# Half-column loads at launch, sample banks in turn, and sample and layernorm work at other places in a two-layer decoder step

## The edit

1. Launch: the first input comes in half columns (8 for rows 0 to 511, the parameters, 8 for rows 512 to 1023), and TensorE starts on three tiles as the first half's columns are normalised. The sample's first norm moves into the `m` tiles, in passes 0 and 2.
2. The sample's `m` tiles run together behind the fourth `m` tile, so that all four units are freed there. The sums for the spatial gate's bias run behind `d` instead of behind `cv`.
3. The sample's convolution products of GpSimd get two buffers; its sums and its layernorm move from behind the `u` tiles and the short convolution into both of them.
4. The sample columns of the gates and of `up` alternate between banks 6 and 7; the key and value tiles take a bank of the rotation; attention's turns (`pt`) take bank 7.
5. `x` tiles wait for one head column at a time; the turns and scores within them stand one tile earlier. The first three `up` tiles go chunk by chunk.
6. Pass ends: half of the next input's columns load before the sample's store; the first half's final norm writes to another buffer (`MRf`), which is stored from there, so that pass 3's copies don't wait at that place.

```diff
-            ones_sample("pe_n0", "act_n0", 0, 1)
             ones_half("pe_n0", "act_n0", "act_n0", 0, 1, 0)
-            ones_half("pe_n0", "act_n0", "act_n0", 0, 1, 1)
...
+                    begun = 3
+                    for h in range(2):
+                        if h:
+                            ones_half("pe_n0", "act_n0", "act_n0", 0, 1, 1)
+                        for kc in range(8):
+                            w.wait_ge(*E.at("dve_n0", "h", 1, h, kc))
+                            for ps, ws, a, name, c in first:
+                                ins = pe.matmul(ps[:, h, :], tile(ws, a * 8 + kc), HB[:, kc, hs(h)], start=(kc == 0), stop=(kc == 7))
...
                     if p == 0:
-                        if c:
-                            sample_m(c - 1)
+                        if c == 1:
+                            if q:
+                                ones_sample("pe1", "act1", 1, 1)
+                            else:
+                                ones_sample("pe_n0", "act_n0", 0, 1)
...
-                    sample_m(3)
+                    for c in range(4):
+                        sample_m(c)
...
-                if p == 0:
-                    ps = fixed(7, (q, "lS"), (V, "lS"))
...
+                    if p == 0 and i == 7:
+                        ps = single((q, "lS"), (V, "lS"))
...
-                            fixed(6, (q, "gS", o), (V, "gyS", o))
+                            fixed(6 + o % 2, (q, "gS", o), (V, "gyS", o))
...
-                        ps = fixed(7, (q, "kv", o), (A, "kv", o))
+                        ps = single((q, "kv", o), (A, "kv", o))
...
-                    single((q, "pt", t), (A, "pt", t))
+                    fixed(7, (q, "pt", t), (A, "pt", t))
...
-                w.wait_ge(*E.at(A, "o", 0, 7))
                 for o in range(8):
-                    proj1("x", 0, o, MB, (V, "x", 0, o))
-                    if o in (1, 3):
+                    proj1("x", 0, o, MB, (V, "x", 0, o), ready=lambda kc: (A, "o", 0, kc))
+                    if o in (0, 2):
                         scores(6 + o // 2)
-                    if o in (2, 4, 5, 7):
-                        turn(4 + (2, 4, 5, 7).index(o))
+                    if o in (1, 3, 4, 6):
+                        turn(4 + (1, 3, 4, 6).index(o))
...
-                        fixed(6, (q, "upS", u // 4), (A, "upS", u // 4))
+                        fixed(6 + (u // 4) % 2, (q, "upS", u // 4), (A, "upS", u // 4))
...
-        CTMP = MRf[:, 0:1984].rearrange("p (n k) -> p n k", k=31)
+        CTMP = [MRf[:, o:o + 1984].rearrange("p (n k) -> p n k", k=31) for o in (0, 0, 8192, 8192)]
...
-                    if p == 0 and c < 3:
-                        sample_conv(c + 1)
+                    if p == 0 and c == 1:
+                        sample_conv(1)
...
-                if p == 0:
-                    w.wait_ge(*E.at(V, "l3S"))
-                    rsqrt(STS[:, 1, :], 64, G, "l4S").then_inc(*E.up(G, "l4S"))
+                    if p == 0 and i == 3:
+                        w.wait_ge(*E.at(V, "l3S"))
+                        rsqrt(STS[:, 1, :], 64, G, "l4S").then_inc(*E.up(G, "l4S"))
...
-            columns(0, ZC, "d_zc")
+            for h in range(2):
+                for c in range(8):
+                    sp.dma_start(out=ZC[:, c, hs(h)], in_=xpT[:, c, hs(h)]).then_inc(*E.up(f"d_z{'cb'[h]}{c}", 0, by=16))
+                if h == 0:
+                    sp.dma_start(out=PPt[:], in_=pp_d).then_inc(*E.up("d_pp1", "in", by=16))
...
-                            sp.dma_start(out=o_yp[:, c, h * 512:(h + 1) * 512], in_=X[:, c, hs(h)]).then_inc(*E.up("d_y", 5, by=16))
-                    w.wait_ge(*E.at("d_y", 5))
+                            sp.dma_start(out=o_yp[:, c, h * 512:(h + 1) * 512], in_=MRf[:, c * 1024 + h * 512:c * 1024 + (h + 1) * 512]).then_inc(*E.up("d_y", 5, by=16))
```

More of the change, by code:

```diff
@@ L423, in sample_m @@
                     free("m", c)
+                begun = 0
                 if q == 0:
-                    w.wait_ge(*E.at("dve_n0", "h", 1, 1, 7))
+                    begun = 3
+                    first = []
+                    for i in range(3):
+                        name = "zv" if i % 2 else "zg"
+                        first.append((pair((q, name, i // 2), (V, "u", i // 2) if i % 2 else (A, "sg", i // 2)), wt("m", i // 2), i % 2, name, i // 2))
+                    for h in range(2):
[5 more added lines that the diff above has]
+                                ins = pe.matmul(ps[:, h, :], tile(ws, a * 8 + kc), HB[:, kc, hs(h)], start=(kc == 0), stop=(kc == 7))
+                                if h and kc == 7:
+                                    ins.then_inc(*E.up(P, name, c))
                 else:
@@ L430, in tensor_program @@
                     ws = wt("m", c)
-                    both(pair((q, "zg", c), (A, "sg", c)), lambda kc: tile(ws, kc), hb, 8).then_inc(*E.up(P, "zg", c))
-                    both(pair((q, "zv", c), (V, "u", c)), lambda kc: tile(ws, 8 + kc), hb, 8).then_inc(*E.up(P, "zv", c))
+                    if 2 * c >= begun:
+                        both(pair((q, "zg", c), (A, "sg", c)), lambda kc: tile(ws, kc), hb, 8).then_inc(*E.up(P, "zg", c))
+                    if 2 * c + 1 >= begun:
+                        both(pair((q, "zv", c), (V, "u", c)), lambda kc: tile(ws, 8 + kc), hb, 8).then_inc(*E.up(P, "zv", c))
                     if p == 0:
-                        if c:
-                            sample_m(c - 1)
+                        if c == 1:
[3 more added lines that the diff above has]
+                                ones_sample("pe_n0", "act_n0", 0, 1)
                     else:
@@ L461, in tensor_program @@
                         vs(4 + i)
+                if q == 0:
+                    w.wait_ge(*E.at("dve_pro", "ws"))
+                    for l_ in range(NL):
+                        ps = single(("rs", l_), ("dve_pro", "bias", l_))
+                        pe.matmul(ps, ONE, WST[:, l_, :, :], start=True, stop=True).then_inc(*E.up("pe_pro", "rs", l_))
+                    ps = single(("rsS",), ("dve_pro", "biasS"))
+                    for l_ in range(NL):
+                        ins = pe.matmul(ps[:, l_ * 256:(l_ + 1) * 256], ONE[0:64, :], WSS[:, l_, :, :], start=True, stop=True)
+                    ins.then_inc(*E.up("pe_pro", "rsS"))
                 w0, w1 = wt("v", 0), wt("v", 1)
@@ L564, in tensor_program @@
                     E.mark(P, "bS", i)
+                    if p == 0 and i == 7:
+                        ps = single((q, "lS"), (V, "lS"))
+                        w.wait_ge(*E.at(A, "cvS"))
+                        for a_ in range(2):
+                            for c_ in range(4):
+                                ins = pe.matmul(ps[:, a_ * 64:(a_ + 1) * 64], ONES[:, 1, :], SB1[:, a_ * 256 + c_ * 64:a_ * 256 + (c_ + 1) * 64], start=(c_ == 0), stop=(c_ == 3))
+                        ins.then_inc(*E.up(P, "lS"))
                     if i % 2:
@@ L580, in tensor_program @@
                         if p == 0 and k == 0:
-                            fixed(6, (q, "gS", o), (V, "gyS", o))
-                        both(pair((q, "g", o, k), (A, "g", o, k)), lambda kc: tile(gw, (k % 2) * 8 + kc), hb, 8, PS[:, 6, k * 64:(k + 1) * 64] if p == 0 else None, hsm).then_inc(*E.up(P, "g", o, k))
+                            fixed(6 + o % 2, (q, "gS", o), (V, "gyS", o))
+                        both(pair((q, "g", o, k), (A, "g", o, k)), lambda kc: tile(gw, (k % 2) * 8 + kc), hb, 8, PS[:, 6 + o % 2, k * 64:(k + 1) * 64] if p == 0 else None, hsm).then_inc(*E.up(P, "g", o, k))
                         if k == 1:
@@ L587, in tensor_program @@
                         ride = p == 0 and o > 0
-                        ins = both(pair((q, "y", o, k), (V, "gy", o, k)), lambda kc: tile(yw, k * 4 + kc), lambda kc: Y[k][:, kc, :], 4, PS[:, 6, 256 + k * 64:256 + (k + 1) * 64] if ride else None, lambda kc: YS[:, k, kc, :])
+                        ins = both(pair((q, "y", o, k), (V, "gy", o, k)), lambda kc: tile(yw, k * 4 + kc), lambda kc: Y[k][:, kc, :], 4, PS[:, 6 + o % 2, 256 + k * 64:256 + (k + 1) * 64] if ride else None, lambda kc: YS[:, k, kc, :])
                         ins.then_inc(*E.up(P, "y", o, k))
@@ L625, in proj8, with proj1 @@
                         group(ps, lambda kc: tile(ws, (o % 2) * 8 + kc), lambda kc: src[:, kc, hs(h)], 8).then_inc(*E.up(P, kind, h, o))
-                def proj1(kind, h, o, src, release, sample=None, srel=None):
+                def proj1(kind, h, o, src, release, sample=None, srel=None, ready=None):
                     ws = wt(kind, o // 2)
@@ L633, in proj1 @@
                     for kc in range(8):
+                        if ready is not None:
+                            w.wait_ge(*E.at(*ready(kc)))
                         ins = pe.matmul(ps, tile(ws, (o % 2) * 8 + kc), src[:, kc, hs(h)], start=(kc == 0), stop=(kc == 7))
@@ L734, in tensor_program @@
                     u, a = i // 2, i % 2
[L735 to L738, removed]
```

(102 more changed lines are left out.)

85 lines of the change are left out of this document (21 added, 64 removed).

## The program it belongs to

```python
h = rmsnorm(x, g_mix); z = h @ w_in          # columns: A value and gate, B (3), C (u, v), D, 4 merge gates
a = causal_dwconv(a_val * sigmoid(a_gate), width 31)
y_a = silu(layernorm(a, ln_a_g, ln_a_b)) @ w_a_out
y_b = (gb * causal_dwconv(gc * hb, width 3)) @ w_b_out
u, v = split(gelu(uv)); v = layernorm(v)
y_c = chunk_spatial_gate(u, v, w_s, b_s) @ w_c_out      # u * (W_s v + b), chunks of 128 rows
y_d = (per_group(trailing_means(xd, 2/4/8/16) - xd) * scale_d) @ w_d_out
x = x + (g_a*y_a + g_b*y_b + g_c*y_c + g_d*y_d) @ w_mix_out
x = x + attention(rmsnorm(x, g_xattn) @ w_q, mem_k, mem_v) @ w_xo   # 4 heads, 256 memory rows
up = causal_dwconv(rmsnorm(x, g_ffn) @ w_up, width 3); fa, fb = split(up)
x = x + (silu(fa) * fb) @ w_down
```

## Baseline

| | before |
|---|---|
| median of 3 runs | 3135.82 us |
| lowest, highest | 3135.6, 3331.6 us |
| profiled execution's own time | 3135.15 us |
| its span (slowest core; all 3117.2 to 3133.5) | 3133.5 us |
| busy: TensorE, VectorE, ScalarE, GpSimd | 2775.1, 1529.2, 1041.6, 626.5 us |
| granted TensorE clock, cores | 0.959 to 0.962 |

### One profiled run, no edit

How to read it: one execution, slowest core, us unless ns; L and a number is a source line. 1 busy time by engine, 2 the same in 40 slices (tenths; PEclk the granted TensorE clock), 3 DMA queues, 4 the chain that set the end, 5 groups by cost and what they waited for, 6 DMA issues and landing times.

```text
span 3133.5 us, 43918 instructions; the slowest of 8 cores (3117.2 to 3133.5 us)
## 1 busy us (share of the span) xinstructions
PE 2775.1 (89%) x16742; PEld 1335.4 (43%) x17052; DVE 1529.2 (49%) x1716; ACT 1041.6 (33%) x1670; POOL 626.5 (20%) x758
## 2 busy tenths in 40 slices
PE   4868999899999998888897799989997899987887
PEld 2434444344444444333443344444443444443343
DVE  2753335574364444656246333447625444446542
ACT  2332125443242135333123211454433322354331
POOL 1321000243111000355113200004401100003550
PEclk9989999999999999999998899999998999999998
DMA  7645553488778443333673554337759674333341
GB/s 179 130 88 101 91 91 48 75 144 174 162 132 169 78 70 69 58 55 78 162 170 60 117 92 93 55 61 122 131 125 196 113 155 69 60 82 54 54 89 58
DMA packets 96093, 321.97 MB, mean 103 GB/s; under 512 B 12496, under 2 KB 15056, under 8 KB 94864
## 3 DMA queue, kind: packets, MB, share of 16 engines
q0 software_dynamic: 62064, 225.73, 42.8%
q1 hardware_dynamic: 33824, 93.41, 9.5%
HBM read 497.07 MB, written 30.49 MB: 168 GB/s over the span
## 4 chain that ended last, share of the span: by engine, by line
PE 68%; DVE 11%; POOL 6%; issue 6%; ACT 4%; DMA 3%; SPq 1%; DVEq 0%; POOLq 0%; ACTq 0%
PE PS L334 43%; PE PS L803 8%; PE PS L634 7%; DVE WU L1257 3%; DVE WU L1254 3%; PE PS L341 2%; POOL MR L1755 2%; PE PS L349 1%; PE PS L619 1%; POOL KVU L1771 1%; ACT WU L1071 1%; PE PS L336 1%; POOL KVU L1774 1%; DMA WU<-xmid 1%; PE PS L745 1%
## 5 line engine op out<-in xcount | busy, mean ns | idle before, releaser
L334 PE MATMUL PS<-HB,RING 128*128 128x512 bf16 x6285 | 1505.7, 388 | 190.0 <-ACT WU L1155 54.8
L334 PEld LDWEIGHTS PS<-HB,RING 128*128 128x128 bf16 x6464 | 533.9, 99 | 781.1 <-issue 231.9
L1659 POOL DMA_DIRECT2D RING<-wall x364 | 199.0, 549 | 2083.7 <-PE PS L336 648.0
L1254 DVE SCALAR_TENSOR_TENSOR WU<-PS,PP,WU 128x1023 f32<-128x1023 f32 x352 | 450.8, 1281 | 235.2 <-ACT HF L1146 216.1
L1257 DVE TENSOR_TENSOR WU<-PS,WU 128x1024 f32<-128x1024 f32 (+1 forms) x144 | 176.2, 1224 | 477.2 <-PE PS L334 240.3
L1141 ACT ACTIVATE WU<-PS,PP 128x1024 f32<-128x1024 f32 x176 | 211.1, 1203 | 378.9 <-PE PS L336 139.7
L803 PE MATMUL PS<-MR,RING 128*128 128x512 bf16 x1371 | 313.8, 381 | 5.4 <-POOL MR L1755 3.4
L1034 ACT ACTIVATE WU<-PS 128x1024 f32<-128x1024 f32 x128 | 130.9, 1023 | 538.6 <-PE PS L336 281.8
L1257 DVE TENSOR_TENSOR RX<-RX,PS 128x512 f32<-128x512 f32 (+1 forms) x160 | 122.1, 790 | 348.0 <-PE PS L803 129.8
L336 PE MATMUL PS<-HS,RING 128*128 128x64 bf16 x1472 | 288.8, 196 | 0.3
L334 PE MATMUL PS<-MR,RING 128*128 128x512 bf16 x1001 | 244.6, 379 | 1.2
(11 more groups left out here) (239 smaller groups left out, 2466.7 us busy)
## 6 DMA issues: line engine op xcount, KB each, us to landing
RING<-wall POOLq DMA_DIRECT2D x364, 512.0 KB, 6.9
RX<-WU SPq DMA_DIRECT2D x128, 131.5 KB, 7.5
RING<-ckT POOLq DMA_DIRECT2D x32, 512.0 KB, 9.0
RING<-cvN POOLq DMA_DIRECT2D x32, 512.0 KB, 8.9
WU<-xpT SPq DMA_DIRECT2D x16, 512.0 KB, 16.9
RX<-xpT SPq DMA_DIRECT2D x16, 512.0 KB, 11.6
xmid<-RX SPq DMA_DIRECT2D x16, 512.0 KB, 8.4
WU<-xmid SPq DMA_DIRECT2D x16, 512.0 KB, 15.1
```

Source lines behind the costliest of these rows:

```text
L334: ins = pe.matmul(ps[:, h, :], lhs(kc), rhs(kc)[:, hs(h)], start=(kc == 0), stop=(kc == nk - 1))
L1254: return dve.scalar_tensor_tensor(out=out, in0=in0, scalar=scalar, in1=in1, op0=op0, op1=op1)
L1659: pool.dma_start(out=RING[s][:, :], in_=src).then_inc(*E.up(f"w{s}", name, by=16))
```

## Measured

Run time went down by 5.8%.

| | before | after |
|---|---|---|
| undisturbed executions | 3135.5 to 3135.8 us | 2951.75, 2952.94 us |
| profiled execution, span of its slowest core | 3133.5 us | 2950.0 us |
| TensorE busy | 2775.1 us | 2735.1 us |
| granted TensorE clock, cores | 0.959 to 0.962 | 0.981 to 0.983 |

The ratio is 0.9415, with a 95% interval of 0.9388 to 0.9443.

What follows compares the result with a forecast made beforehand. TensorE bounds the kernel, so gains come only from its waits and refused clock: waits of 163.8 us plus 15 us of clock make 179, less 6 for returning waits: 3136 - 173 = 2963 us, range 2900 to 3035.

Steps and rivals of the forecast that it cites:

- The FFN's sample bank: FFN of the prompt's second half: TensorE waits 54.8 us for ScalarE to empty one bank (L1155); two banks remove all.
- clock term: Behind the sample layernorm's wait: clock 0.74 over 40 us, 10.4 us lost per layer; 15 us back for both.
- The gates' sample bank: Gates: TensorE waits 26.1 us for the one sample bank (L1257); two banks in turn take away all of it.
- The sample's layernorm: Sample layernorm behind the short convolution's work (L1022): two waits, 32.8 us, all counted as gained by starting four tiles earlier.
- The shifted copies of pass 3: Shifted copies queued behind the first half's output: a 20.1 us wait, moved to later, all counted as gain.
- The launch: Launch: TensorE waits 27.6 of 30.4 us (L855) for the last loads; half columns let it begin earlier, 20 us counted.
- Attention: Scores wait 19.3 us for a bank (L668) that the turns share; 10 us counted as gain.
- Small waits and costs "cancel": Elsewhere: small waits the same edits end and waits that return were let cancel, with 6 us for the second.
- The feared return of waits: Some waits will return, as key/value tiles take a bank of the rotation and weights are freed later; 6 us allowed.
- that rival: Gate stage, 16 tiles in two layers, waits some 16 us a tile: 3210 us; slower by over 2% had chance 0.03.

## Afterwards

### Why the prediction came out right in sum, and off in most of its terms

The prediction was 2963 us (2900 to 3035), faster; 2952 us was measured, at a ratio of 0.9415 (0.9388 to 0.9443). The main cause of the outcome is the alternation of two PSUM banks for the sample columns of the FFN's `up` tiles: put alone into the kernel before it gave 3057 instead of 3136 us, and taken alone out of the kernel after it raised the time from 2952 to 3030 us, 79 and 78 of the 184 us. A second cause is that the sample group's layernorm no longer holds back a PSUM bank that the gates need: with the two moves that see to this put back, the kernel took 2971 to 2978 instead of 2952 us. That the sum came within 11 us is luck in good part: terms that were too small by 64 us in all met terms that were too large by 53.

**The FFN's sample bank, predicted 54.8 us, measured 77 us: too small.** The mechanism was right: TensorE waited for ScalarE to empty the one bank, ten times. The step that failed is the size. Around each wait TensorE's granted clock fell to about half (0.51 and 0.57 in two stretches of 7 and 4 us where the waits ended, 1.00 in the 34 us between), so that in the first of the two stages its own busy time was 9.4 us longer as well (165.6 against 156.1 us; clock 0.92 against 0.99), and in the second 10.9 us. The prediction gave a clock term only to the layernorm's stretch, where the rows showed 0.74, and none here. The Trainium skill ("PSUM — Partial Sum Buffer", "Summary: rules for kernel authors") says to have an engine read PSUM in a different bank from the one that a matmul is writing (or at least a different quadrant), and to guard by bank with semaphores. The traces show what such guarding costs where one bank is used for both: ten waits of up to 5.5 us, and none with two banks.

**The gates' sample bank, predicted 26.1 us, measured 23.7 us: right.** TensorE's busy time there stayed at 217.6 and 217.4 us and its 7 waits a layer went away. This rests on the two traces; the edit wasn't run alone.

**The sample's layernorm, predicted 32.8 us and 15 us of clock, by an earlier start: too large, and the link that held TensorE not seen.** The stretches of the short convolution gained 18.9 and 18.0 us, 36.9 instead of 47.8. The step that failed in the size is the clock term: TensorE's busy time there fell by 1.2 and 3.2 us, not by 15. The prediction multiplied the missing 0.26 of the clock by all of 40 us, but TensorE was busy in only 23.1 of them; the low clock fell mostly on time in which it waited. The `cv`, `u` and layernorm stretches ahead gained another 19 us, from small waits that the prediction had not summed.

As for the mechanism, the layernorm did end late for TensorE, but the earlier start of GpSimd's 10.6 us power by itself counted for little: put back behind the weight units it cost 3 us (2955 us). In the kernel before, VectorE's scaling, which waits for that power, stood ahead of the product that frees a PSUM bank for the gates; the change also puts it behind. With this order put back as well, the kernel took 2971 to 2978 us and TensorE's wait of 13.9 us was back. The early power with the old order was not run; by an estimate from the trace of the kernel after it would cost TensorE some 1.6 us a layer, so each of the two moves would do most of the work alone. The prediction took the releaser that the profile names (`ACT SS`) as it stood. That activation and VectorE's product both follow the same late scaling within 0.6 us, and only the product reads the bank. With both moves put back, some 8 us a layer of the gain remain: there lies a wait of 5.7 us for VectorE's copy of the layernorm's sums, which went away; what carries the rest stays open. The Trainium skill ("PSUM — Partial Sum Buffer", "Engine vs sequencer instructions") states that the queues of ScalarE, VectorE and GpSimd are strictly first in, first out; the runs agree: moved behind a scaling that waited 9.7 us for GpSimd, the product started at 211.4 instead of 202.4 us.

**The shifted copies of pass 3, predicted 20.1 us, measured -1.9 us: wrong.** These copies queued behind the output stores of the prompt's first half. The prediction wrote that the wait "is moved to later" and counted all of it as gain. It moved to another place in the same pass, from the `cv` tiles to the `d` and `v` tiles: the final norm's output now lies in a buffer that pass 3's pooling results overwrite, so VectorE waited 24.8 us for the same stores, and through ScalarE's copies TensorE waited 15.2 us, at a clock of 0.76 over that stretch. With the stores cut to 8 of 512 columns each, so that most of that output is not written, the kernel took 2929 us: a gain of up to 23 us is there, and the change doesn't take it.

**The launch, predicted 20 us, measured 7.8 us: too large.** The failed step is that half columns would let TensorE begin 20 us earlier. Its waits at launch sum to 25.4 us instead of 39.1, so 13.7 us went. ScalarE's squares, which TensorE needs first, still waited 14.9 us for the first columns, while the DMA engines were 0.90 busy. Of the gain, the `d` and `v` stretches gave back 3.4 us, where work was moved in, and the clock between 28 and 48 us was 0.91 where it had been 1.00. This is read from the traces alone.

**Attention, predicted 10 us, measured 4.2 us: too large.** The prediction counted half of the 19.3 us that scores waited for banks as gain, since the turns of the softmax weights would leave those banks. The scores' waits went away altogether, but the turns, which had waited 1.2 us, now wait 24.4 us, 18.8 of it for VectorE's normalised weights and 5.6 for ScalarE to empty the bank of their own. Most of the wait only went from one kind of tile to the other. This is read from the traces alone.

**Small waits and costs "cancel": not quite.** The end of pass 1 gained 17.0 us, which the prediction had nowhere. With the four columns loaded late again that stage was 4.6 us longer on the slowest core and no longer on four of the eight; which of the other edits carries the rest stays open. The feared return of waits (key and value tiles in the rotation, weights freed later) left no row: the gates run at 217.4 us busy of 220. (The prediction put that rival at 3210 us; 16 tiles at 16 us are 256 us, which on its own forecast makes 3219.)

### What to carry to other kernels

A wait of the bottleneck engine can be worth more than its length, here 77 us for ten waits of 54.8 us, some 39 us apart within a stage, since the engine's own work got slower around them: take the clock of the whole stretch, not only the idle time. When a buffer is moved to end a wait, find who writes the new buffer next and when, for the wait may only change its place. And where the profile names a releaser, look in the timeline for the instruction that reads the contested bank: what stands ahead of it in its engine's program can be the cause.

### What the runs showed of the hardware

The granted clock does not follow a stretch's own idle time alone. The layernorm stretches of passes 0 and 2 in the kernel after have the same length, the same waits of TensorE (3.7 and 0.9 or 1.0 us) and nearly the same DMA share, and clocks of 0.75 and 1.00:

```profile
147.50:161.30 13.80, 10.14 (x49) 4.21 (x48) 11.11 (x8) 8.00 (x8) 6.66 (x6) 0.75 0.41 77
1575.30:1589.10 13.80, 10.08 (x66) 4.84 (x66) 11.10 (x8) 8.00 (x8) 6.67 (x6) 1.00 0.42 78
```

At the higher clock TensorE got 66 matmuls done in the same busy time, at the lower one 49. Why the clock differs is not visible in these rows; a single stretch's clock is therefore a poor measure of what an edit there is worth. GpSimd's power on 128 x 64 values took 10.58 to 10.59 us in every run, as long as nearly nine of VectorE's instructions on 128 x 1024 values (1.23 us each).
